# Gate and up projections fed with unnormalised X, rstd applied to their results

## The edit

In the four feed-forward blocks the projections take X times its feature scale in place of the normalised h. Since rstd belongs to a token, that is a column of the result, it is multiplied onto gate and up when they are read from PSUM. The shift of the first two layers is carried as two extra moving columns, so their matmuls have 258 columns; column 256 of a result is then the shift's share, added as SiLU's bias and in the gating product. The high and low parts of chunk c are made as soon as the residual of the block before has written it, between the chunks of the residual. TensorE takes the first two tiles together, chunk by chunk, with the sum of squares of each chunk behind its 12 matmuls; the other tiles run as before. Gate and up of a tile now lie in two banks, three tiles deep. The modulation of a feed-forward block is computed ahead of the residual.

The diff, without the declarations of semaphores and buffers:

```diff
@@ tensor: ffn(s)
-                for j in range(FC):
-                    k, h, l = split_tile("GU")
-                    b = j % 6
-                    claim(b)
+                n = S + 2 if s < 4 else S
+                def free(j):
+                    b, at_j = 2 * (j % 3), FC * f + j + 1
+                    claim(b)
+                    claim(b + 1)
+                    rel[b] = [(s_gs, at_j)]
+                    rel[b + 1] = [(s_us, at_j)]
+                    return b
+                def step(b, h, l, c, kc):
+                    a = slice(1024 * c + kc * 128, 1024 * c + kc * 128 + 128)
+                    t = mm3(banks[b + c][:, 0:n], h[:, a], l[:, a], HHX[:, kc, 0:n], HLX[:, kc, 0:n], kc == 0,
+                            kc == KC - 1)
+                    if kc == KC - 1:
+                        t.then_inc(s_grp, 1)
+                two = []
+                for j in range(2):
+                    k, h, l = split_tile("GU")
+                    two.append((free(j), h, l))
                     q.wait_ge(s_lo, k + 1)
-                    parts = [(128, 1024 * c, banks[b][:, 256 * c:256 * c + 256]) for c in range(2)]
-                    if j == 0:
-                        blocks2_first(parts, h, l, lambda kc: (s_hl, 8 * s + kc + 1))
-                    else:
-                        blocks2(parts, h, l)
-                    rel[b] = [(s_pv, FC * f + j + 1)]
+                if s < 4:
+                    q.wait_ge(s_sl, f + 1)
+                for kc in range(KC):
+                    q.wait_ge(s_hl, 8 * s + kc + 1)
+                    for b, h, l in two:
+                        for c in range(2):
+                            step(b, h, l, c, kc)
+                    stat_add(2 * s, kc)
+                for j in range(2, FC):
+                    k, h, l = split_tile("GU")
+                    b = free(j)
+                    q.wait_ge(s_lo, k + 1)
+                    for c in range(2):
+                        for kc in range(KC):
+                            step(b, h, l, c, kc)
@@ scalar
+            def scaled_h(s):
+                if s < 4:
+                    q.wait_ge(s_modrd, 2 * s + 1)
+                    copy(HHX[:, :, S:S + 2], MOD[:, 0:KC].unsqueeze(2).to_broadcast([128, KC, 2])).then_inc(s_sh, 1)
+                    q.wait_ge(s_a4, s + 1)
+                for c in range(KC):
+                    q.wait_ge(s_x, 8 * (s - 1) + c + 1)
+                    o = V_NORM2 + 16 * (s - 4) + c
+                    copy(HH[:, c, :], X[:, c, :], scale=A4[:, c:c + 1] if s < 4 else VEC[:, o:o + 1]).then_inc(s_hh, 1)
+                    square(2 * s, c, X[:, c, :])
+                rstd(2 * s)
@@ scalar: ffn(s)
                 for j in range(FC):
-                    k = next_tile()
-                    q.wait_ge(s_grp, GRP_END[k])
-                    if j >= 2:
-                        q.wait_ge(s_pv, FC * f + j - 1)
-                    e.activation(ff.SG[j % 2], banks[j % 6][:, 0:256], ACT.Silu).then_inc(s_si, 1)
+                    next_tile()
                     if j:
                         a_high(j - 1)
+                    q.wait_ge(s_gs, FC * f + j + 1)
+                    g = ff.SG[j % 2]
+                    if s < 4:
+                        e.activation(g[:, 0:S], g[:, 0:S], ACT.Silu, bias=g[:, S:S + 1]).then_inc(s_si, 1)
+                    else:
+                        e.activation(g[:, 0:S], g[:, 0:S], ACT.Silu).then_inc(s_si, 1)
@@ vector: residual(s), n = s + 1
+                def low(c):
+                    a = A4[:, c:c + 1] if n < 4 else VEC[:, o2 + c:o2 + c + 1]
+                    q.wait_ge(s_hh, 8 * n + c + 1)
+                    stt(HL[:, c, :], X[:, c, :], a, HH[:, c, :].bitcast(F), ALU.mult, ALU.subtract).then_inc(s_hl, 1)
                 for c in range(KC + 1):
+                    if scaled and c >= 2:
+                        low(c - 2)
                     if c < KC:
...
                         stt(Y[:, c, :], Y[:, c, :], g, RS[:, :], ALU.mult, ALU.mult).then_inc(s_dve, 1)
...
                         tt(X[:, c - 1, :], X[:, c - 1, :], Y[:, c - 1, :], ALU.add).then_inc(s_x, 1)
+                if scaled:
+                    low(KC - 1)
@@ vector: ffn(s)
+                n = S + 2 if s < 4 else S
+                q.wait_ge(s_x, 8 * s)
                 for j in range(FC):
-                    next_tile()
+                    k = next_tile()
                     background()
-                    q.wait_ge(s_si, FC * f + j + 1)
+                    gate, up = banks[2 * (j % 3)], banks[2 * (j % 3) + 1]
+                    g, v = ff.SG[j % 2], ff.PV[j % 2]
+                    q.wait_ge(s_rs, 2 * s + 1)
+                    q.wait_ge(s_grp, GRP_END[k] - 1)
                     if j >= 2:
+                        q.wait_ge(s_pv, FC * f + j - 1)
                         q.wait_ge(s_al, FC * f + j - 1)
-                    tt(ff.PV[j % 2], ff.SG[j % 2], banks[j % 6][:, 256:512], ALU.mult).then_inc(s_pv, 1)
+                    tt(g[:, 0:n], gate[:, 0:n], RSX[:, 0:n], ALU.mult).then_inc(s_gs, 1)
+                    q.wait_ge(s_grp, GRP_END[k])
+                    tt(v[:, 0:n], up[:, 0:n], RSX[:, 0:n], ALU.mult).then_inc(s_us, 1)
                     if j:
                         a_low(j - 1)
+                    q.wait_ge(s_si, FC * f + j + 1)
+                    q.wait_ge(s_us, FC * f + j + 1)
+                    if s < 4:
+                        stt(v[:, 0:S], v[:, 0:S], v[:, S:S + 1], g[:, 0:S], ALU.add, ALU.mult).then_inc(s_pv, 1)
+                    else:
+                        tt(v[:, 0:S], v[:, 0:S], g[:, 0:S], ALU.mult).then_inc(s_pv, 1)
                 a_low(FC - 1)
@@ vector: the loop over the blocks
             for s in range(8):
-                if s < 4:
+                if s < 4 and s % 2 == 0:
                     modulation(s)
-                make_h(s)
+                if s % 2 == 0:
+                    make_h(s)
...
+                if s + 1 < 4 and s % 2 == 0:
+                    modulation(s + 1)
                 residual(s)
```

More of the change, by code:

```diff
@@ L237, in build @@
         X = sb([128, KC, S])
-        HH = sb([128, KC, S], R)
-        HL = sb([128, KC, S], R)
+        HHX = sb([128, KC, S + 2], R)
+        HLX = sb([128, KC, S + 2], R)
+        HH, HL = HHX[:, :, 0:S], HLX[:, :, 0:S]
         Y = sb([128, KC, S])
-        RS = sb([128, S])
+        RSX = sb([128, S + 2])
+        RS = RSX[:, 0:S]
         LN = sb([128, S])
@@ L288, in build @@
         s_hh = sem("h_high")
+        s_sh = sem("shift_high")
         s_take = sem("taken")
@@ L315, in build @@
         s_modrd = sem("mod_read")
+        s_a4 = sem("mod_scale")
+        s_sl = sem("shift_low")
+        s_gs = sem("gate_scaled")
+        s_us = sem("up_scaled")
         s_yh = sem("h_scaled")
@@ L430, in build @@
         hy.X1, hy.X2, hy.QD, hy.KD = ([BIAS[:, 6 + 2 * k + n, :] for n in range(2)] for k in range(4))
-        ff.SG = [Y[:, 4 + k, :] for k in range(2)]
-        ff.PV = [Y[:, 6 + k, :] for k in range(2)]
+        tail = Y[:, :, :].rearrange("p c s -> p (c s)")[:, KC * S - 4 * (S + 2):]
+        ff.SG, ff.PV = ([tail[:, (2 * x + k) * (S + 2):(2 * x + k + 1) * (S + 2)] for k in range(2)] for x in range(2))
         def hv(a):
@@ L653, in ffn @@
                 f = s // 2
-                for j in range(FC):
+                n = S + 2 if s < 4 else S
[14 more added lines that the diff above has]
+                for j in range(2):
                     k, h, l = split_tile("GU")
-                    b = j % 6
-                    claim(b)
+                    two.append((free(j), h, l))
                     q.wait_ge(s_lo, k + 1)
-                    parts = [(128, 1024 * c, banks[b][:, 256 * c:256 * c + 256]) for c in range(2)]
-                    if j == 0:
-                        blocks2_first(parts, h, l, lambda kc: (s_hl, 8 * s + kc + 1))
-                    else:
-                        blocks2(parts, h, l)
-                    rel[b] = [(s_pv, FC * f + j + 1)]
+                if s < 4:
[13 more added lines that the diff above has]
+                            step(b, h, l, c, kc)
                 for m in range(KC):
-                    b = (FC + m) % 6
+                    b = (2 + m) % 6
                     claim(b)
@@ L961, in tensor @@
             for s in range(8):
-                if s:
+                if s and s % 2 == 0:
                     for c in range(KC):
@@ L1023, in make_h @@
                 for c in range(KC):
-                    q.wait_ge(s_yh, 8 * s + c + 1)
+                    q.wait_ge(s_yh, 4 * s + c + 1)
                     if s < 4:
@@ L1067, in a_high @@
                     q.wait_ge(s_pv, FC * f + j + 1)
-                    copy(ff.AH[:, j, :], ff.PV[j % 2]).then_inc(s_ah, 1)
+                    copy(ff.AH[:, j, :], ff.PV[j % 2][:, 0:S]).then_inc(s_ah, 1)
                 for j in range(FC):
-                    k = next_tile()
-                    q.wait_ge(s_grp, GRP_END[k])
-                    if j >= 2:
```

(54 more changed lines are left out.)

## The computation

```python
def rms_norm(x, w):
    xf = x.astype(jnp.float32)
    y = xf * lax.rsqrt(jnp.mean(xf * xf, axis=-1, keepdims=True) + RMS_EPS)
    return (y * w.astype(jnp.float32)).astype(x.dtype)

def swiglu(h, w_in, w_out):
    gate, up = jnp.split(h @ w_in, 2, axis=-1)
    return (jax.nn.silu(gate) * up) @ w_out
...
        x = x + gate * rms_norm(y, norm_w[layer, 0, 1])          # end of the mixer block
        shift, scale, gate = jnp.split((c @ mod_w[layer, 1] + mod_b[layer, 1])[:, None, :], 3, axis=-1)
        h = rms_norm(x, norm_w[layer, 1, 0]) * (1.0 + scale) + shift
        y = swiglu(h, ffn_w_in[layer], ffn_w_out[layer])
        x = x + gate * rms_norm(y, norm_w[layer, 1, 1])
```

## The kernel as it stood

| | |
|---|---|
| time, median of 3 runs | 1555.06 us (1550.28 to 1556.17) |
| time of the profiled execution | 1556.54 us |
| its span | 1554.6 us |
| mean granted TensorE clock | 0.939 of full speed |
| TensorE matmul / weight load busy | 1392.6 us (90%) / 1313.8 us (85%) |
| VectorE busy | 900.5 us (58%) |
| ScalarE busy | 664.7 us (43%) |
| chain that ended last, by engine | TensorE 76%, VectorE 11%, ScalarE 7%, issue 3%, DMA 2% |

### Its profile

The page is one execution under the profiler, slowest core; times in us unless marked ns, Lnnn a source line. Parts: engine busy times, 40 slices in busy tenths (PEclk is TensorE's granted clock), DMA queues, the critical chain, the costliest instruction groups (busy, mean ns, idle before and its releaser), DMA issues.

```text
span 1554.6 us, 24457 instructions
## 1 busy us (share of the span) xinstructions
PE 1392.6 (90%) x10452; PEld 1313.8 (85%) x10452; DVE 900.5 (58%) x1445; ACT 664.7 (43%) x1084; POOL 23.1 (1%) x48
## 2 busy tenths in 40 slices
PE   2889789999988789999988978999998987899996
PEld 1777579999877788999978867999997877799996
DVE  5577857775566557554455465555445645655443
ACT  1444344434354435444344453544434444544342
POOL 0000000000000000000000000000000000000000
PEclk9899889999989998999999889999998988999998
DMA  9736427766536343544533222454452322254451
GB/s 385 266 122 258 167 90 270 281 236 221 199 134 248 147 163 136 177 169 150 195 132 129 82 82 109 162 177 154 166 200 109 121 82 82 101 196 174 147 176 48
DMA packets 41191, 258.19 MB, mean 166 GB/s; under 512 B 4587, under 2 KB 6795, under 8 KB 16508
## 3 DMA queue, kind: packets, MB, share of 16 engines
q1 hardware_dynamic: 34320, 211.53, 37.7%
q0 software_dynamic: 5856, 42.21, 7.3%
q10 hardware_dynamic: 908, 2.91, 0.5%
HBM read 255.29 MB, written 1.08 MB: 165 GB/s over the span
## 4 chain that ended last, share of the span: by engine, by line
PE 76%; DVE 11%; ACT 7%; issue 3%; DMA 2%; SPq 0%; DVEq 0%; ACTq 0%
PE bank L545 22%; PE bank L546 22%; PE bank L547 22%; PE bank L550 8%; DVE t L1403 5%; ACT t L990 3%; DVE t L1433 2%; DMA t<-wall 2%; DVE t L1406 2%; ACT t L999 1%; DVE t L1614 1%; PE bank L713 1%; ACT t L1109 1%; PE bank L691 1%; DVE t L1628 1%
## 5 line engine op out<-in xcount | busy, mean ns | idle before, releaser
L545 PE MATMUL bank<-t 128*128 128x256 f32 x3056 | 889.9, 291 | 37.6 <-DVE t L1403 19.6
L546 PE MATMUL bank<-t 128*128 128x256 f32 x3056 | 877.0, 287 | 0.0
L547 PE MATMUL bank<-t 128*128 128x256 f32 x3056 | 876.3, 287 | 0.0
L1403 DVE TENSOR_TENSOR t<-t 128x2048 fp32r<-128x2048 f32 (+8 forms) x505 | 552.0, 1099 | 350.3 <-ACT t L990 335.5
L545 PEld LDWEIGHTS bank<-t 128*128 128x128 f32 x3056 | 598.1, 196 | 46.1 <-issue 32.3
L546 PEld LDWEIGHTS bank<-t 128*128 128x128 f32 x3056 | 597.6, 196 | 1.8 <-issue 0.5
L547 PEld LDWEIGHTS bank<-t 128*128 128x128 f32 x3056 | 596.9, 195 | 0.3
L990 ACT ACTIVATE t<-t 128x2048 fp32r<-128x2048 f32 (+3 forms) x213 | 365.0, 1714 | 62.4 <-PE bank L547 58.1
L550 PE MATMUL bank<-t 128*128 128x64 f32 (+9 forms) x962 | 200.5, 361 | 78.6 <-DMA t<-consts 24.7
L550 PEld LDWEIGHTS bank<-t 128*128 128x128 f32 (+4 forms) x962 | 142.7, 213 | 119.1 <-issue 39.1
L1075 ACT ACTIVATE t<-bank 128x256 f32<-128x256 f32 x88 | 33.8, 384 | 280.4 <-PE bank L547 280.4
(11 more groups left out here) (81 smaller groups left out, 323.7 us busy)
## 6 DMA issues: line engine op xcount, KB each, us to landing
t<-wall SPq DMA_DIRECT2D x150, 1024.0 KB, 4.8
t<-wall SPq DMA_DIRECT2D x64, 704.0 KB, 4.1
t<-wall POOLq DMA_DIRECT2D x40, 1024.0 KB, 6.5
t<-wall SPq DMA_DIRECT2D x6, 512.0 KB, 3.7
t<-scratch SPq DMA_DIRECT2D x1, 2048.0 KB, 9.8
t<-wall SPq DMA_DIRECT2D x2, 576.0 KB, 4.0
t<-xin ACTq DMA_DIRECT2D x1, 1024.0 KB, 9.5
out<-t SPq DMA_DIRECT2D x1, 1024.0 KB, 3.9
```

Of the source, the lines that this page charges most:

```text
L545: e.matmul(out, lh, rh, start=first, stop=False, skip_group_check=True)
L546: e.matmul(out, lh, rl, start=False, stop=False, skip_group_check=True)
L547: return e.matmul(out, ll, rh, start=False, stop=last, skip_group_check=True)
L1403: return e.tensor_tensor(out, a, b, op)
```

## Forecast, written ahead of the run

TensorE was taken to bound the feed-forward blocks. Heads +4 us, the first block's loop some 4 and wider matmuls about 2 summed to +9 to +10 us, giving 1564 us, range 1551 to 1577.

## Timing with the edit

The edit cost 1.2% of the run time.

The changed kernel takes 1572.20 us, median of 4 runs (1571.67 to 1574.81), against 1555.62 us before (median of 4 runs, one more than in the table above). The two medians give a ratio of 1.0107; the estimate from the single runs is 1.0117, 95% interval 1.0097 to 1.0136. The change makes the kernel slower by about 17 us, or 1%. The profiled execution took 1574.81 us (span 1573.1 us, before 1554.6), mean granted clock 0.933 (before 0.939).

The account below looks back on a forecast made before the run.

Parts of the forecast that it names:

- The earlier start does not last: Head of each feed-forward block: projection starts about 9 us sooner, but the third tile's late split cuts that to 0.6 us.
- The head's size: Heads of the four feed-forward blocks: 0.6 us gained, clock costs about 1.6 us again, net +1.0 us per block, +4 in all.
- The ring of split, background step, read, SiLU and split: First feed-forward block: this loop takes 6.05 us per tile over TensorE's 5.8, for 22 background steps, some 4 us.
- Two more columns: First two feed-forward blocks: matmuls with two more columns in 258 cost about 2 us together.
- The way to the other side: Feed-forward heads: no low clock in two tiles, more third-split overlap; about 5 us kept per block, 1537 us; faster 0.13.

## Afterwards

### Why the forecast had the direction and half of the size

The forecast was 1564 us, 9 us slower (range 1551 to 1577); measured were 1572.20 us, 17 us slower. The main cause of the outcome is a matter of order in the programs of ScalarE and VectorE: the split of the third weight tile stands behind an rstd that now comes late, and the background step (VectorE's instruction of 1.22 us for later blocks) stands ahead of the scaled read of gate that SiLU needs. The first made the heads of the four blocks (from the output projection to the fifth tile) 8.7 us longer in sum where they should have become shorter; the second is 9.3 of the 10.0 us that the first block lost from its fifth tile on. With the split moved ahead of the rstd alone the kernel took 1545.95 us, with the background step moved behind the reads alone 1561.68, with both 1537.10, against 1572.20 with the change and about 1555 before.

- **The earlier start does not last: right.** Forecast was that the projection starts about 9 us sooner and that the rstd, then 1.90 us on ScalarE and 2.29 us on VectorE, hold up the third tile for some 5 us. The start came 9.0 us sooner, TensorE stopped for 5.21 us, and the split moved ahead of the rstd gave 21.5 us back over the four heads. The Trainium skill's page "PSUM — Partial Sum Buffer", section "Engine vs sequencer instructions", says that the queues of ScalarE and VectorE are strictly first in, first out. The trace agrees: ScalarE idled 3.31 us ahead of the rstd, with a split behind it whose weights had landed 40 us before (at 576.1), and VectorE 7.08 us in turn.
- **The head's size: too small, a term mis-sized.** Forecast was +1.0 us, worked out on the second block and taken four times, +4 in all; measured +1.9, +2.5, +2.1 and +2.2, together +8.7. In the second block the clock after the stop cost 1.5 us, as forecast (1.6). The miss there is in the phase in which the first two tiles run chunk by chunk: it took 17.7 us where 16.5 was reckoned. Eight chunks at full clock, 1.86 us each, make 14.9 us; the lower clock (a mean of 0.84 from 595 to 616) cost 2.8 us in it and not 1.6. In the other blocks this phase took 16.7 us, near the forecast. The first lost more after the stop instead: its third tile took 8.3 us for 5.8. The last two had less to gain: before the change their third tile started 23.6 and 23.5 us after the residual, in the second block 24.5.
- **The ring of split, background step, read, SiLU and split: the term that was mis-sized most.** Forecast was 6.05 us per tile over TensorE's 5.8, and for 22 tiles "some 4 us" (22 times the difference would be 5.5; why it was put at 4 is not said). The pace was nearly right, 6.16 us against 5.8, and so was its cost while the tiles ran: from the fifth tile to the last 4.7 us, 108.8 us against 104.2 with the background step moved. But the block lost 10.0. The sum counted the pace and not the lag that is left at the end: VectorE and ScalarE, then about a tile behind, stalled the down projection for 0.39 and 1.93 us, a dip of the clock followed, and it took 69.7 us against 65.1 with the step moved, 4.6 us that were put at nothing. With the step moved both parts vanished: the block took 169.3 us from its fifth tile on, for 178.6.
- **Two more columns, about 2 us over two blocks: near in size, but no net loss.** With the background step moved, each of the two blocks with 258 columns took 169.3 us from the fifth tile on, 0.7 more than before (168.6), 1.4 us together. But each block with 256 columns took 0.7 us less than before (167.9), which the forecast did not have, and over the four blocks this cancels.
- **The way to the other side** was named as 1537 us, about 5 us kept in each block if the third split overlaps. As it was built it did not overlap. With both edits the kernel took 1537.10, but that the numbers meet is chance: the heads kept 3.1 us each and not 5 (144.0 against 156.6 before, over four), and 2.5 us lie outside the blocks in the profiled executions.

### What to carry to other kernels

When work moves to an earlier point, look at what stands behind it in each in-order program: a step that was harmless there (the next weight split behind an rstd) becomes the critical one if what it waits behind now ends later, and buffered tiles should be kept to cover that wait. When a result gains another hop between two engines, add up the ring through both of their programs, not their busy shares, and put the filler behind the hop and not ahead of it. And a ring slower than the bound engine costs twice: its pace for as long as it lasts, and its lag where the next stage needs the last result.

### What the runs showed of the hardware that was not expected

- At full clock the matmuls' pitch from the fifth gate and up tile to the down projection was 0.1200 us before (103.68 us for 864), and with the change 0.1189 with 256 columns (102.72, third block) and 0.1206 with 258 (104.16, second block with the background step moved). The blocks with 256 columns ran faster than before although only banks and readers had changed; gate and up lie in two banks now, but the banks alone were not tried.
- Stretches that no edit touches differ between the runs. The mixer between the third and fourth block took 145.4 us with the change and 141.2 us with the split moved ahead, at mean granted clocks of 0.85 and 0.91:

```profile
1181.00:1326.00 145.00, 121.27 (x825) 108.58 (x824) 80.80 (x169) 67.05 (x142) 0.00 (x0) 0.85 0.28 102
```

```profile
1158.70:1299.90 141.20, 117.42 (x828) 104.76 (x826) 81.20 (x169) 67.54 (x143) 0.00 (x0) 0.91 0.30 105
```

VectorE and ScalarE worked the same time in both. Nor does the split by itself decide it: with both edits the mixer between the second and third block took 145.6 us, with the split moved alone 141.2. Differences of a few us between whole kernels are therefore safer read block by block. Why the clock differed there was not settled.
